# Attention: where the weighted sums of the last step stand among the transposes of this step

**Trace summary.** How to read it: one execution, slowest core, us unless ns; L and a number is a source line. 1 busy time by engine, 2 the same in 40 slices (tenths; PEclk the granted TensorE clock), 3 DMA queues, 4 the chain that set the end, 5 groups by cost and what they waited for, 6 DMA issues and landing times.

```text
span 3313.6 us, 53097 instructions
## 1 busy us (share of the span) xinstructions
PE 3005.1 (91%) x20010; PEld 2447.0 (74%) x20010; DVE 2215.5 (67%) x5340; ACT 1009.9 (30%) x1487; POOL 1219.7 (37%) x1072
## 2 busy tenths in 40 slices
PE   8997989996999866689999999999999999999997
PEld 4444666545777666678988888888888888888876
DVE  2223544336898889868887777777777777777445
ACT  2223555312233278722221122222222221222212
POOL 0000000001222300023357767666666676675241
PEclk9998999998999989999999999999999999999998
DMA  5213111112111126797799999999999999999684
GB/s 190 99 65 117 38 46 33 47 45 99 59 57 56 48 64 182 242 308 267 255 324 386 380 368 383 384 372 387 381 381 379 378 389 374 390 377 343 225 323 168
DMA packets 330176, 779.27 MB, mean 235 GB/s; under 512 B 45648, under 2 KB 147280, under 8 KB 328528
## 3 DMA queue, kind: packets, MB, share of 16 engines
q0 software_dynamic: 129024, 469.82, 37.8%
q1 hardware_dynamic: 178512, 288.92, 24.9%
q10 hardware_dynamic: 22400, 17.32, 1.6%
HBM read 699.42 MB, written 72.35 MB: 233 GB/s over the span
## 4 chain that ended last, share of the span: by engine, by line
PE 45%; DVE 9%; DMA 5%; issue 3%; ACT 1%; POOL 1%; SPq 0%; DVEq 0%; ACTq 0%
PE psum L1890 21%; PE psum L1906 19%; PE psum L1932 5%; DVE first L1575 4%; DMA u_ring<-u_rows,eid 3%; DVE one L1568 1%; DMA scr_g<-gates 1%; DVE acc L2095 1%; DVE u_lo L2059 1%; POOL v_ring L1863 1%; ACT u_hi L1987 1%; DVE second L1578 1%; DMA v_ring<-v_rows,eidT 1%; DVE w_lo L2076 0%; DMA v_raw<-v_rows 0%
## 5 line engine op out<-in xcount | busy, mean ns | idle before, releaser
L1863 POOL DMA_INDIRECT v_ring<-v_rows,eidT x448 | 593.6, 1325 | 413.0 <-PE psum L1932 303.4
L1855 POOL DMA_INDIRECT u_ring<-u_rows,eid x448 | 513.0, 1145 | 302.1 <-DVE dots L2103 199.8
L2103 DVE CUSTOM_DVE_ANT_0 u_ring<-u_ring,rows 128x1024 f32<-128x1024 f32 x448 | 545.3, 1219 | 100.9 <-DMA u_ring<-u_rows,eid 99.6
L1890 PE MATMUL psum<-hn_hi_e,u_hi 128*128 128x288 f32 x1792 | 530.2, 296 | 8.9 <-PEq L107 5.5
L1906 PE MATMUL psum<-w_hi,v_hi 128*128 128x288 f32 x2048 | 466.7, 310 | 71.5 <-DVE acc L2095 60.4
L1890 PE MATMUL psum<-hn_lo_e,u_hi 128*128 128x288 f32 x1792 | 528.0, 295 | 0.0
L1890 PE MATMUL psum<-hn_hi_e,u_lo 128*128 128x288 f32 x1792 | 527.7, 294 | 0.0
L2095 DVE TENSOR_TENSOR acc<-psum,acc 128x576 f32<-128x576 f32 x504 | 380.3, 755 | 143.4 <-PE psum L1906 133.2
L1906 PEld LDWEIGHTS psum<-w_hi,v_hi 128*128 128x128 f32 x2048 | 335.1, 194 | 175.0 <-issue 93.2
L1906 PE MATMUL psum<-w_lo,v_hi 128*128 128x288 f32 x2048 | 447.4, 301 | 0.0
L1906 PE MATMUL psum<-w_hi,v_lo 128*128 128x288 f32 x2048 | 447.1, 301 | 0.0
(11 more groups left out here) (243 smaller groups left out, 4232.4 us busy)
## 6 DMA issues: line engine op xcount, KB each, us to landing
v_raw<-v_rows SPq DMA_DIRECT2D x128, 512.0 KB, 7.0
u_raw<-uT SPq DMA_DIRECT2D x112, 512.0 KB, 8.1
w<-scr_g SPq DMA_DIRECT2D x128, 288.0 KB, 5.9
scr_g<-gates SPq DMA_DIRECT2D x3, 8192.0 KB, 30.8
scr_m<-st_m SPq DMA_DIRECT2D x8, 1024.0 KB, 4.0
w_raw<-in_w_pq SPq DMA_DIRECT2D x8, 1024.0 KB, 6.4
u_raw_r<-uT SPq DMA_DIRECT2D x16, 512.0 KB, 3.5
scr_g<-gates ACTq DMA_DIRECT2D x1, 7680.0 KB, 36.1
```

The source lines that it names most:

```text
L1855: pool.indirect_dma_start(u_ring[:, n % U_RING, :], None, core.i["u_rows"], bass.IndirectOffsetOnAxis(eid[:, x // 2, x % 2, k:k + 1], 0)). ...
L1863: pool.indirect_dma_start(v_ring[:, m % V_RING, :], None, core.i["v_rows"], bass.IndirectOffsetOnAxis(eidT[:, x // 2, col:col + 1], 0)).th ...
L1890: last = nc.tensor.matmul(ps[:, a, 0:COLS], x[:, c, j, :], y[:, j, a * COLS:(a + 1) * COLS], start=m == 0, stop=m == len(terms) - 1)
L2103: nc.vector.tensor_tensor_reduce(out=u, in0=u, in1=rows[:, x % 2, :], scale=1.0, scalar=0.0, op0=ALU.mult, op1=ALU.add, accum_out=dots[:, ...
```

**Old kernel.**

| What | Value |
|---|---|
| median of 3 runs | 3320.5 us (3315.7 to 3323.35) |
| the profiled execution | 3315.37 us, span 3313.6 us |
| granted TensorE clock, mean | 0.975 |
| busy in the span | PE 91%, DVE 67%, ACT 30%, POOL 37% |
| first head turned to last weighted sum | 291.21 to 624.72 us of the span |
| largest groups of the chain that ended last | experts, L1890 21% and L1906 19% |

**Computes.**

```python
sc = jnp.einsum('bqhe,bkhe->bhqk', qblk, k).astype(jnp.float32) * scale
sc = jnp.where(kpos[None, :] <= qpos[:, None], sc, NEG_INF)
p = jax.nn.softmax(sc, axis=-1)
return jnp.einsum('bhqk,bkhe->bqhe', p, vf)
```

**Change tried.** In every step but the first, the weighted sums of step s-1 are issued behind the first fill of step s instead of behind the last one. In steps with one fill (i = 0..3) TensorE's order stays as it was; in steps with two fills (i = 4..7) the sums stand between them. No other engine's program is changed, nor any wait.

```diff
                 for f in range(len(fills(s))):
                     turn(s, 0, f)
                     turn(s, 1, f)
-                if s:
-                    weigh(s - 1)
+                    if s and f == 0:
+                        weigh(s - 1)
                 for p, n in due(s):
                     turn_head(p, n)
             weigh(STEPS - 1)
```

**Forecast.** The prediction took TensorE, running in order almost without a gap, to bound attention. Its terms, -18 +18 +4 us, came to about no change, 4 us to the slow side: 3324 us, 8 in 10 between 3313 and 3335.

**After the run.** The kernel needs nearly the same time, 0.21% more.

The changed kernel took 3321.0 us (median of 14, 3317.0 to 3331.3) against 3314.8 us for the kernel before (median of 14): a ratio of 1.0021, with a 95% interval of 1.0011 to 1.0031; the two medians alone give 1.0019. It is slower by about 6 us. The profiled execution has a span of 3319.8 us, 6.2 us more than before.

A forecast was written before the change was run, and what follows sets the result against it.

The forecast's parts named there:

- waits for bank copies that go: Two-fill steps: TensorE's waits for copies emptying the banks vanish, 0.4 to 0.7 us in 32 steps, about 18 us less.
- head turns that begin to wait for VectorE's scaling: Behind the second fill, query blocks 4 to 6: uncovered wait, some 0.85 us in 21 steps, 18 us more.
- exponentials that come late on ScalarE: Block 6 to 7 and 7 to next pair: TensorE waits behind short scores, 0.6 us per pair, 4 us more.
- within 0.2%: Whole kernel: time within 0.2% of the kernel before, chance 0.52.
- slower by over 0.2%: Whole kernel: slower than the kernel before by over 0.2%, chance 0.35.

The follow-up runs named there:

- both edits: The changed kernel with VectorE's scaling and ScalarE's first exponential ahead of the second copies: ratio 0.9946 to the kernel before, median 3296.7 us, attention 319.0 us.

**Why the prediction was right.**

The prediction was a sum of three terms: waits for bank copies that go (-18 us), head turns that begin to wait for VectorE's scaling (+18 us), exponentials that come late on ScalarE (+4 us); 3324 us against 3320.5, 4 us slower. The kernel was 6.2 us slower in the medians of 14, with the interval wholly on the slow side. Blocks below are the query blocks 0 to 7 of a pair of heads; blocks 4 to 7 have two fills.

- **The main cause: a wait moved, it did not go.** With the weighted sums between the fills, TensorE no longer waits for the first copies (9.4 us of idle before the second fills fell to nothing). But the next head's turn came to stand right behind the second fill. It needs a bank that VectorE frees with the last operation of the step, behind its own second copy. Idle time ahead of head turns rose from 14.5 to 31.7 us in attention, 17.2 us more, 0.82 us in each of 21 steps; forecast were 0.85 us and 18 us. Putting the scaling ahead of the second copy took exactly these waits away and shortened attention from 343.8 to 330.3 us, below the 335.6 of the kernel before. Where the first exponential stood ahead of the second copy as well, the same move gave 19.6 us (338.6 to 319.0), so the wait cost somewhat more than its idle time and than the forecast.
- **The removed waits came out in the sum, with two errors that offset.** With VectorE's scaling and ScalarE's first exponential both ahead of the second copies, attention took 319.0 us with the sums between the fills and 335.2 us with the sums in the old place: the place of the sums gives 16.2 us, net of what was still left of the late exponentials; forecast were 18. In blocks 4 to 6 of seven pairs the kernel with both gained 16.6 us against the kernel before, 0.79 us a step, where the forecast reckoned with 0.56. It took 14 transposes without a wait as 14/8 of 1.09 us, 1.91 us; but 2, 6 and 8 in a row take 0.44, 0.87 and 1.09 us, 0.11 us for each further one, so that 14 in a row would take about 1.75 us and the wait in that step is 0.72 us (an estimate). In block 7, in turn, only 1.0 us came in seven steps, 0.14 each: there TensorE still waited for exponentials, the eight transposes of a first fill taking 1.26 us instead of 1.09 (in the second pair).
- **The late exponentials cost about what was forecast.** Taking the first head's exponential ahead of the second copy gave 2.8 us back in block 7 over seven pairs. In block 0 of the next pair the change added 0.26 to 0.28 us in most pairs: its two transposes took 0.71 us instead of 0.44, the second one waiting for the second head's exponential. That one stood behind the late copy in every kernel with the sums between the fills, and the wait stayed, smaller, with the first exponential early (0.61 us) and with both edits (0.61). The trace puts this part on the exponentials; no run moved the second one to show it. The two parts are some 4.5 us (an estimate: 2.8 us and six times 0.27), forecast were 4.
- **The two chains stand one behind the other in block 6.** The scaling put ahead alone won 3.5 us there and lost 3.5 us in block 7, where TensorE then waited for the exponentials; only with the first exponential put ahead too was the gain kept (5.1 us less than before the change in block 6). This is most of why the scaling alone gave 13.5 us, the exponential alone 5.2, and both together 24.8.
- **What the sum left out: the last step.** It had no term for the end, where the last pair has no scores and no head left to lie between the second fill and the next transposes. From the first transposes of step 62 to the last sum the changed kernel took 14.7 us instead of 10.6. With the old order in the last two steps alone attention took 339.8 us instead of 343.8, which makes this 4.0 us of the 8.2 us by which attention grew. The trace has it as two waits for exponentials of 1.38 and 0.48 us, one of 1.25 us for the scaling, and 28 products that took 3.10 us instead of 1.75, at a lower granted clock. Without it attention grew by 4.2 us, which is the sum that was forecast.

Luck had a part in how near the figure came. The wait that goes and the wait that comes were both sized too small (0.56 us a step for 0.79, and 0.85 for about 0.93, which is 19.6 us over 21 steps), and nearly cancel as they did in the forecast; the missing 4.0 us at the end were as large as the whole difference that was forecast. And 3321.0 us lies close to 3324 also because the kernel before has a median of 3314.8 us over 14 executions, where the forecast started from 3320.5. Of the three outcomes the forecast held "within 0.2%" for the likeliest (0.52). The measured ratio is 1.0021, and its interval of 1.0011 to 1.0031 lies on both sides of that border, so it does not decide between this and "slower by over 0.2%" (0.35).

Attention grew by 8.2 us in the trace and the span by 6.2; attention began 0.3 us earlier, and the stages behind it were 1.7 us shorter in that execution, which no run here explains and which is small against what executions of one kernel differ by.

The Trainium skill, in "Trainium Architecture — The Big Picture", section "What this means for kernel authors", calls the engines independent processors, where one blocks another only through a semaphore between them. The trace agrees: the head's bank was freed at 366.27 us and the head was turned at 366.38, while VectorE had done the mask and the copy that stand ahead of the scaling in its own order.

**What to carry to other kernels.**

Work that is moved into a gap also leaves a place, and what stood behind it there loses its cover: look up what the instruction that moves up waits for, on which engine that releaser stands, and in which place of its queue. An operation that frees a buffer should stand ahead of work that waits for the same engine's late results, if its own inputs are ready. Look at the ends of a loop apart, where the filler work is missing.

**What the runs showed of the hardware.**

Short idle times at the end cost more than themselves. In the changed kernel TensorE was busy for 2.0 of the 3.9 us from 620.6 to 624.5, waiting for two exponentials (1.38 and 0.48 us), and then the granted clock fell to the lower of its two levels (1.2 of 2.4 GHz) for most of the next stretch. The view by stretches, with span, busy time of PE, PEld, DVE, ACT and POOL, then the granted clock:

```profile
620.60:624.50 3.90, 2.04 (x16) 1.47 (x14) 1.08 (x5) 3.31 (x7) 0.00 (x0) 1.00 0.00 0
624.50:628.00 3.50, 3.50 (x34) 3.12 (x32) 0.69 (x1) 0.09 (x1) 0.00 (x0) 0.54 0.02 5
628.00:632.60 4.60, 3.35 (x46) 2.89 (x44) 1.15 (x4) 0.77 (x2) 0.00 (x0) 0.98 0.00 0
```

28 products took 3.10 us there and 1.75 us at the full clock, in the kernel before. With the scaling alone put early the waits were 1.38 and 0.47 us, the granted clock of the next 3.0 us was 0.56, and the products took 3.03 us. With the first exponential early, alone or with the scaling, the waits were 0.34 us for a copy and 0.42 us for an exponential, and the same products took 1.75 us. The Trainium skill, in "TensorE: Matmul & The Clock Gate", section "Part 1: The HAM clock gate", says that the clock has two states only and that activity releases the throttle; the trace agrees, with 0.54 as the mean of a stretch that is nearly all at the lower one, and with 0.98 in the next one, behind 3.50 us in which TensorE was busy throughout.
